# Attention scores as plain fp32 products in two row halves, and value products with high and low parts side by side

## The diff under test

Queries and keys aren't split any more: they are plain fp32 tiles, `qT` and `kT`, with an even and an odd head in the two row halves (the normalising step puts heads there in that order), and each score is one fp32 product of 64 rows. The two row halves write to two PSUM banks, `sc[0]` and `sc[1]`, which also serve as turn banks for transposes. The value tiles hold high and low part side by side as 128 columns (64 + 64), so a window unit's value product is two products of 512 columns. The halves of the result that come from the low parts land in rows 64 to 127; ScalarE copies them out (`y_half`), VectorE adds them to the high halves (`y_sum`), and the gate is multiplied in by a step of its own on GpSimd (`product`). Rings grow (raw 4 to 5, probabilities 4 to 5, scores 3 to 4), 3 zeroings of value tiles go, and the order texts of all engines but the DMA issuer are written anew.

```diff
-RAW_RING, W_RING, P_RING, S_RING = 4, 5, 4, 3
+RAW_RING, W_RING, P_RING, S_RING = 5, 5, 5, 4
 PE_TEXT = """
 ...
-mem.3.1 mem.4.0 mem.4.1 mem.5.0 mem.5.1 halo_keys@2 mem.6.0 mem.6.1 mem.7.0 mem.7.1 scores.0 g1.0.0 queries.1.0@2
+halo_keys@2 g0.4.0 g0.4.1 scores.0 g0.5.0 queries.1.1@1 g0.5.1 g0.6.0 scores.1 g0.6.1 g0.7.0 g0.7.1 queries.1.0@0
 ...
-o0.3.1 pv.7@2 p.8@1 scores.11 p.9@0 o1.3.0 o1.3.1 p.10@2 o0.4.0 o0.4.1 pv.9@1 p.11@0 o1.4.0 o1.4.1 o0.5.0 pv.11@2
-o0.5.1 o1.5.0 o1.5.1 o0.6.0 o0.6.1 o1.6.0 o1.6.1 o0.7.0 o0.7.1 o1.7.0 o1.7.1 end.0 end.1 end.2 end.3 end.4
+p.9@0 o0.3.0 p.8@1 o0.3.1 o1.3.0 o1.3.1 o0.4.0 p.10@1 pv.9@0 o0.4.1 o1.4.0 o1.4.1 p.11@1 o0.5.0 o0.5.1 o1.5.0 o1.5.1
+o0.6.0 pv.11@0 o0.6.1 o1.6.0 o1.6.1 o0.7.0 o0.7.1 o1.7.0 o1.7.1 end.0 end.1 end.2 end.3 end.4
 ...
+        def segment_scores(u, s):
+            width, per_bank = 512 // segments(u), segments(u) // 2
+            return sc[s // per_bank][:, s % per_bank * width:(s % per_bank + 1) * width]
 ...
+            def product(g, t):            # GpSimd
+                tiles, cols = y_tiles(g, t)
+                wait_y(pool, g, t)
+                for i in gates_of(g):
+                    pool.wait_ge(gate_set, count(DVE_ORDER, "gate", i))
+                pool.tensor_tensor(y[:, tiles, cols], y[:, tiles, cols], gate[:, tiles, cols], ALU.mult).then_inc(
+                    y_prod_pool, 1)
 ...
-                for a in range(2):
-                    rows = slice(64 * a, 64 * a + 64)
-                    last = act.activation(half_queries(slice(0, 64), g, t, a), heads(bank_of(f"queries.{g}.{t}")[rows, :]), ACT.Copy,
-                                          scale=gq[rows, 0:1])
-                last.then_inc(q_hi, 1)
+                act.activation(qT[:, g, t].rearrange("p c j q -> p j c q"),
+                               bank_of(name)[:].rearrange("p (j c q) -> p j c q", c=2, q=CHUNK), ACT.Copy,
+                               scale=gq[:, 0:1]).then_inc(free_sem(name), 1)
 ...
+            def half_outputs(u):          # ScalarE
+                wait_full(act, f"pv.{u}")
+                n = PAIRED.index(u)
+                if n >= 2:
+                    wait_read(act, f"pv.{PAIRED[n - 2]}")
+                act.activation(y_lows[y_rows(u), :], bank_of(f"pv.{u}")[64:128, :], ACT.Copy).then_inc(y_half, 1)
 ...
-            def queries_low(g, t):        # VectorE; keys_low, halo_keys_low and mem_keys_low go too
 ...
-                dve.tensor_tensor(y[:, tiles, cols], src, gate[:, tiles, cols], ALU.mult).then_inc(free_sem(name), 1)
+            def y_sum(u):                 # VectorE
+                name, rows = f"pv.{u}", y_rows(u)
+                dve.wait_ge(y_half, count(ACT_ORDER, "y_half", u))
+                for h in range(2):
+                    if u < WIN_UNITS:
+                        c, g = win_unit(u)
+                        to = y[64 * h:64 * h + 64, 4 * g:4 * g + 4, c * CHUNK:(c + 1) * CHUNK]
+                        hi = bank_of(name)[0:64, :].rearrange("p (k h n) -> p k h n", h=2, n=CHUNK)[:, :, h, :]
+                        lo = y_lows[rows, :].rearrange("p (k h n) -> p k h n", h=2, n=CHUNK)[:, :, h, :]
+                    ...
+                    last = dve.tensor_tensor(to, hi, lo, ALU.add)
+                last.then_inc(free_sem(name), 1)
 ...
-                    for s in range(4):
-                        for part in range(2):
-                            last = pe.matmul(sc[:, s * P:(s + 1) * P],
-                                             qS[:, g, t, 2 * s + c % 2].rearrange("p a q -> p (a q)"),
-                                             kS[:, part, slots, :], start=(part == 0), stop=(part == 1))
+                    for i in range(2):
+                        for a in range(2):
+                            rows = slice(64 * a, 64 * a + 64)
+                            last = pe.matmul(segment_scores(u, 2 * a + i),
+                                             qT[rows, g, t, c % 2, 2 * i:2 * i + 2, :].rearrange("p j q -> p (j q)"),
+                                             kT[rows, slots, :], start=True, stop=True)
 ...
-                    for hp in range(2):
-                        head = 2 * hp + a
-                        for part in range(2):
-                            last = pe.matmul(sc[:, hp * N_MEM:(hp + 1) * N_MEM], mq[:, head, t * P:(t + 1) * P],
-                                             mk[:, head, part, :], start=(part == 0), stop=(part == 1))
+                    for a in range(2):
+                        rows = slice(64 * a, 64 * a + 64)
+                        last = pe.matmul(segment_scores(u, a), mq[rows, k, t * P:(t + 1) * P], mk[rows, k, :], start=True, stop=True)
 ...
-                transposes(bank, un[:, t, :], 4).then_inc(turn_full[TURN[name][0]], 1)
+                transposes(bank, un[:, t, :], 2).then_inc(turn_full[TURN[name][0]], 1)
 ...
-                    for a in range(2):
-                        for part, v_part in PASSES:
-                            place = 2 * v_part + 1 - a
-                            last = pe.matmul(bank[:, 0:256].rearrange("d (s q) -> d s q", s=4),
-                                             v[:, place:place + 2, :].rearrange("p a d -> p (a d)"), p[:, part, :, a, :],
-                                             ...
+                    v = (vO if c % 2 else vE)[:, 2 * (c // 2) + g].rearrange("p a d -> p (a d)")
+                    for part in range(2):
+                        last = pe.matmul(bank[:], v, pT[:, slot(u, P_RING), part, :], start=(part == 0), stop=(part == 1))
 ...
-                            for part, v_part in PASSES:
+                            for part in range(2):
+                                last = pe.matmul(bank[:, hp * TOK:(hp + 1) * TOK].rearrange("d (t q) -> d t q", t=TILES),
+                                                 mv[:, kt, 2 * hp + a].rearrange("p a d -> p (a d)"),
 ...
```

More of the change, by code:

```diff
@@ L75 @@
-o0.5.1 o1.5.0 o1.5.1 o0.6.0 o0.6.1 o1.6.0 o1.6.1 o0.7.0 o0.7.1 o1.7.0 o1.7.1 end.0 end.1 end.2 end.3 end.4
+q0.6 q0.7 q1.0.0 q1.0.1 q1.1.0 q1.1.1 q1.2.0 keys.1@2 q1.2.1 q1.3.0 keys.0@3 q1.3.1 q1.4.0 q1.4.1 q1.5.0 q1.5.1 r@2
+q1.6.0 q1.6.1 q1.7.0 q1.7.1 queries.0.0@2 g0.0.0 g0.0.1 queries.0.1@3 g0.1.0 g0.1.1 g0.2.0 g0.2.1 g0.3.0 g0.3.1
+halo_keys@2 g0.4.0 g0.4.1 scores.0 g0.5.0 queries.1.1@1 g0.5.1 g0.6.0 scores.1 g0.6.1 g0.7.0 g0.7.1 queries.1.0@0
+mem.0.0 scores.2 p.0@1 mem.0.1 mem.1.0 mem.1.1 mem.2.0 mem.2.1 mem.3.0 p.1@0 pv.0@1 mem.3.1 scores.3 mem.4.0 mem.4.1
@@ new lines @@
+mem.5.0 pv.1@1 mem.5.1 scores.4 mem.6.0 mem.6.1 mem.7.0 p.2@0 mem.7.1 scores.5 g1.0.0 p.3@1 g1.0.1 g1.1.0 scores.6
+g1.1.1 g1.2.0 pv.3@1 g1.2.1 pv.2@0 g1.3.0 g1.3.1 g1.4.0 scores.7 mem_keys.0@0 g1.4.1 g1.5.0 g1.5.1 g1.6.0 p.5@1 g1.6.1
+p.6@0 g1.7.0 g1.7.1 g2.0 g2.1 p.4@1 g2.2 g2.3 g2.4 g2.5 mem_keys.1@1 g2.6 pv.4@0 pv.6@1 scores.8 g2.7 o0.0.0 pv.5@0
+scores.9 o0.0.1 o1.0.0 o1.0.1 p.7@0 o0.1.0 o0.1.1 scores.10 o1.1.0 o1.1.1 o0.2.0 pv.7@1 o0.2.1 scores.11 o1.2.0 o1.2.1
+p.9@0 o0.3.0 p.8@1 o0.3.1 o1.3.0 o1.3.1 o0.4.0 p.10@1 pv.9@0 o0.4.1 o1.4.0 o1.4.1 p.11@1 o0.5.0 o0.5.1 o1.5.0 o1.5.1
@@ L95 @@
[L95 to L99, removed]
@@ new lines @@
+halo_norm w_lo.16 sums.4 x_var.2 variance.4 norm.5 negated.0 w_lo.17 w_lo.18 norm.4 recip.0 negated.1 w_lo.19 z.0
+w_lo.20 z.1 gate.0 recip.1 p_lo.0 halo_values_lo gate.1 negated.2 w_lo.21 y_sum.0 p_lo.1 negated.3 w_lo.22 recip.2
+y_sum.1 negated.4 recip.3 w_lo.23 sums.6 variance.6 negated.5 mem_values_lo.0 norm.6 w_lo.24 p_lo.3 sums.7 p_lo.2
+y_lo.0.0 variance.7 mem_values_lo.1 negated.6 y_sum.2 y_sum.3 w_lo.25 recip.5 recip.6 negated.7 w_lo.26 y_lo.0.1
+w_lo.27 recip.4 recip.7 z.2 p_lo.5 z.3 norm.7 w_lo.28 gate.2 p_lo.4 gate.3 p_lo.6 w_lo.29 y_sum.4 negated.8 z.4
@@ L102 @@
+w_lo.30 y_sum.5 y_sum.6 negated.9 gate.4 w_lo.31 p_lo.7 y_lo.1.0 negated.10 recip.9 recip.8 w_lo.32 recip.10
+negated.11 y_sum.7 recip.11 w_lo.33 p_lo.8 p_lo.9 y_lo.1.1 w_lo.34 p_lo.10 y_sum.9 w_lo.35 p_lo.11 y_sum.11 y_lo.2.1
+y_lo.2.0
 """
 POOL_TEXT = """
[L104 to L106 removed]
+minus_dist x_power.0 power.1 power.0 power.2 power.3 x_power.1 halo_power power.5 x_power.2 power.4 normalise.0
@@ L107 @@
+normalise.1 normalise.2 product.0.0 normalise.3 power.6 power.7 product.0.1 normalise.5 normalise.6 normalise.4
+normalise.7 product.1.0 normalise.9 normalise.8 normalise.10 product.1.1 normalise.11 product.2.1 product.2.0
 """
@@ L117 @@
 POOL_UNITS = [i[0] for name, i in POOL_ORDER if name == "w_lo"]
+PAIRED = [i[0] for name, i in PE_ORDER if name == "pv"]
 SCORED = [i[0] for name, i in PE_ORDER if name == "scores"]
-TURN_BANKS, LONE_BANK = 3, 2
+TURN_BANKS, LONE_BANK, HALO_BANK = 4, 2, 3
 def turn_slots():
@@ L190, in encoder_layer @@
         h_raw = sb("halo_raw", [P, 2 * P])
[L193 to L202, removed]
+        qT = sb("qT", [P, KV_HEADS, TILES, 2, GROUP // 2, CHUNK])
+        mk = sb("mk", [P, 2, N_MEM])
+        kT = sb("kT", [P, KV_HEADS * (CHUNKS + 1), CHUNK])
```

(108 more changed lines are left out.)

173 lines of the change are left out of this document (73 added, 100 removed).

## The program it belongs to

```python
u = rms_norm(x, norm_g[i]) @ w_in[kind][j]
u_mix, u_memq, u_gate = jnp.split(u, [MIXER_IN[kind], MIXER_IN[kind] + MEM_WIDTH], axis=-1)
# window: q, k normed per head
logits = jnp.einsum('bnqkgd,bnskd->bnkgqs', q, kb) * HEAD_DIM ** -0.5
logits = logits - slopes[:, :, None, None] * dist
m = jnp.maximum(jnp.max(logits, axis=-1, keepdims=True), sink_f)
p = jnp.exp(logits - m)
p = p / (jnp.sum(p, axis=-1, keepdims=True) + jnp.exp(sink_f - m))
out = jnp.einsum('bnkgqs,bnskd->bnqkgd', p, vb)
# memory: the same with 256 keys, no sink, softmax
y = jnp.concatenate([y_mix, y_mem], axis=-1) * jax.nn.silu(u_gate)
x = x + y @ w_out[i]
```

## The kernel as it stood

| | |
|---|---|
| median of 3 runs | 148.94 us (148.76 to 150.15) |
| profiled execution, its time | 149.24 us |
| its span on the slowest core (core 1) | 146.4 us |
| spans of the eight cores | 144.4 to 146.4 us |
| PE busy | 137.0 us (94%), 834 matmul records |
| PEld busy (weight loads) | 119.7 us (82%) |
| DVE busy | 115.7 us (79%) |
| ACT busy | 99.2 us (68%) |
| POOL busy | 37.5 us (26%) |
| DMA queue 1 | 24.93 MB, 55.0% of 16 engines |

### One profiled run, no edit

The page is one execution under the profiler, slowest core; times in us unless marked ns, Lnnn a source line. Parts: engine busy times, 40 slices in busy tenths (PEclk is TensorE's granted clock), DMA queues, the critical chain, the costliest instruction groups (busy, mean ns, idle before and its releaser), DMA issues. The chain is left out here.

```text
span 146.4 us, 2568 instructions; the slowest of 8 cores (144.4 to 146.4 us)
## 1 busy us (share of the span) xinstructions
PE 137.0 (94%) x834; PEld 119.7 (82%) x834; DVE 115.7 (79%) x262; ACT 99.2 (68%) x214; POOL 37.5 (26%) x54
## 2 busy tenths in 40 slices
PE   7968999997999999899999999999999988999992
PEld 7745888885789999688799899999888867988881
DVE  0376884559999899999989999999999997752053
ACT  5276664849998999994596888894688878340000
POOL 8500000048083007200052554420052245100000
PEclk9999999999999999999999999999999999999999
DMA  5799999999988995495862440413443100000025
GB/s 122 178 350 303 321 300 323 294 252 339 220 212 271 359 360 182 143 281 170 254 204 98 143 137 16 143 20 128 143 142 103 46 0 2 0 0 4 0 104 182
DMA packets 8732, 25.08 MB, mean 171 GB/s; under 512 B 1232, under 2 KB 2000, under 8 KB 8720
## 3 DMA queue, kind: packets, MB, share of 16 engines
q1 hardware_dynamic: 8720, 24.93, 55.0%
HBM read 23.87 MB, written 1.05 MB: 170 GB/s over the span
## 5 line engine op out<-in xcount | busy, mean ns | idle before, releaser
L697 DVE TENSOR_TENSOR w_split<-raw,w_split 128x1024 fp32r<-128x1024 f32 (+1 forms) x34 | 39.1, 1161 | 4.5 <-ACT w_split L521 3.9
L521 ACT ACTIVATE w_split<-raw 128x1024 fp32r<-128x1024 f32 x30 | 31.6, 1056 | 6.2 <-DMA raw<-in_w 3.6
L1017 PE MATMUL acc<-xn,w_split 128*128 128x256 f32 x240 | 32.1, 286 | 0.0
L1017 PEld LDWEIGHTS acc<-xn,w_split 128*128 128x128 f32 x240 | 29.8, 191 | 0.1
L1049 PE MATMUL acc<-w_split,y_split 128*128 128x512 f32 (+1 forms) x120 | 29.3, 390 | 0.0
L1049 PEld LDWEIGHTS acc<-w_split,y_split 128*128 128x128 f32 x120 | 21.3, 188 | 3.9 <-issue 0.2
L490 POOL TENSOR_TENSOR p_score<-p_score,rinv 128x512 f32<-128x512 f32 x12 | 14.2, 1190 | 30.7 <-DVE rinv L888 30.7
L656 ACT ACTIVATE p_score<-p_score,nmax 128x129 f32<-128x129 f32 (+1 forms) x40 | 16.5, 414 | 5.7 <-DVE nmax L881 5.6
L480 POOL TENSOR_TENSOR ur<-uvar,half 128x8 f32<-128x8 f32 (+1 forms) x8 | 14.7, 1851 | 20.4 <-DVE uvar L756 16.2
L990 PE MATMUL turn<-w_split,xn 128*128 128x512 f32 x48 | 11.7, 396 | 0.0
L979 PE MATMUL acc<-w_split,xn 128*128 128x512 f32 x48 | 11.7, 391 | 0.0
(11 more groups left out here) (112 smaller groups left out, 210.1 us busy)
## 6 DMA issues: line engine op xcount, KB each, us to landing
raw<-in_w SPq DMA_DIRECT2D x30, 512.0 KB, 5.1
raw<-in_w SPq DMA_DIRECT2D x4, 256.0 KB, 5.8
y<-in_w SPq DMA_DIRECT2D x2, 512.0 KB, 10.9
x_tok<-in_x SPq DMA_DIRECT2D x2, 512.0 KB, 17.0
y<-in_memT SPq DMA_DIRECT2D x4, 256.0 KB, 9.0
gate<-in_mem SPq DMA_DIRECT2D x2, 512.0 KB, 9.0
gate<-in_xT SPq DMA_DIRECT2D x3, 320.0 KB, 9.2
out<-x_tok SPq DMA_DIRECT2D x3, 256.0 KB, 2.2
```

The source lines that it names most:

```text
L521: act.activation(ws[:, j % W_RING, 0, :], unit_place(j), ACT.Copy).then_inc(w_hi, 1)
L697: dve.tensor_tensor(ws[:, j % W_RING, 1, cols], unit_place(j)[:, cols], ws[:, j % W_RING, 0, cols].bitcast(F32), ALU.subtract).then_inc(w_ ...
L1017: last = pe.matmul(bank[:, i * TOK:(i + 1) * TOK], weights(j, b, slice(first_col + i * P, first_col + (i + 1) * P)), x_part(k, a, slice(0, ...
```

## Timing with the edit

The kernel now needs 4.7% less time.

| | before | after |
|---|---|---|
| median | 149.49 us (148.76 to 150.15, 4 runs) | 142.56 us (141.89 to 142.96, 4 runs) |
| ratio | | 0.953, 95% interval 0.946 to 0.960 |
| profiled execution, its time | 149.24 us | 142.21 us |
| its span on the slowest core | 146.4 us | 140.4 us |
| spans of the eight cores | 144.4 to 146.4 us | 139.4 to 140.4 us |

A forecast was written before the change was run, and what follows sets the result against it. TensorE was taken as the bound, with VectorE also full from 100 to 110 us. Scores -2, values -3.6, transposes -0.5 and waits +1.5 summed to -4.6 us, forecasting 144.3 us, range 139.5 to 149.8.

The forecast's parts named there:

- TensorE is the bound: Where the change acts: from 100 to 110 us TensorE is busy for all 10.00 us, and VectorE too.
- work taken from it mostly leaves the end: TensorE never rests long enough to hide an off-path gain, so what is taken from it should mostly shorten the kernel.
- the sign: Window from 100 to 110 us: VectorE is busy for all 10.00 us, as TensorE is.
- both engines must get less work: From 100 to 110 us: TensorE and VectorE must both be relieved for the time to fall.
- VectorE loses 5 us and so doesn't take over: VectorE: loses queries' low parts (6.0 us), gating (4.1) and keys' low parts, gains additions (8); some 5 us less.
- 2 us less for scores: Window and memory scores: neighbouring products in different row halves and banks overlap; full overlap 2.5 us less, 2 taken.
- in series 6.1 us more: Scores without overlap: window 11.5 us and memory 5.8 us, 6.1 us more than today.
- The prediction's way to a slower kernel: Scores: row halves don't overlap, each fp32 record costs 0.18 us; +3.5 us, 152.4 us; slower by over 1% 0.13.
- 3.6 us less for the value products: Value products on TensorE: from 10.6 us to 4.9 us for the window and 2.1 us for memory.
- 0.5 us for the transposes: TensorE: four fewer transposes of memory keys give some 0.5 us.
- 1.5 us of waits for the longer way to the last operand of the output: From a value product through copy, addition, product and split to the output's last operand: may cost 1.5 us in waits.
- 6.1 were counted: TensorE's relief in the sum: 2 us from scores, 3.6 from value products, 0.5 from transposes.

The follow-up runs named there:

- both cuts together: Kernel before without the third value product and without VectorE's work on the queries' low parts: 146.02 us, ratio 0.976 (0.971 to 0.982).

## Afterwards

### Why the time was right and the account of it only half

**What made the kernel faster.** The change took 6.9 us off 149.5 us, and two things came together: less work on TensorE and VectorE, and a new order of the steps with what goes with it. The first is shown. With both engines cut by about as much as the change cuts them but in the old order, the kernel before came down by only 3.1 us (ratio 0.980, 0.972 to 0.987; the change has 0.953, 0.946 to 0.960). TensorE was busy for 132.4 us and VectorE for 111.8 us there, against 133.1 and 111.0 us in the changed kernel. So less work explains some 3 to 4 us. The rest, again some 3 to 4 us, is known by subtraction only. It is idle time of TensorE, 12.4 us with the cuts in the old order and 7.3 us in the changed kernel, and everything else that the change does can have a share in it: the new order, the larger rings, the second score bank and fourth bank for transposes, the gate products on GpSimd. None of these was tried apart.

**What the new order does.** In the timeline of TensorE the first score products move from 70.1 to 54.3 us, and the attention's VectorE work starts with them. These are the first scores of the kernel before and of the one after:

```profile
70.14 1.08 PE L1101 MATMUL sc<-k_split,q_split 128*128 128x128 f32 x8
```

```profile
54.33 0.71 PE L1104 MATMUL sc<-kT,qT 64*128 64x128 f32 x8
```

And this is the last value product with the projection behind it, before:

```profile
129.04 1.58 PE L1196 MATMUL turn<-pT,mv 128*128 128x256 f32 x12
130.45 12.47 PE L1049 MATMUL acc<-w_split,y_split 128*128 128x512 f32 x57
```

and after:

```profile
126.24 1.11 PE L1192 MATMUL turn<-pT,mv 128*128 128x256 f32 x8
127.19 9.74 PE L1048 MATMUL acc<-w_split,y_split 128*128 128x512 f32 x45
```

Before, attention is pressed into the 59 us from 70 to 129, VectorE is full there (9.89 to 10.00 us of 10 from 80 to 120), and of the 57 projection records kept for the end 33 need nothing of the last unit. Afterwards attention has 72 us, 12 of those 33 have moved in between its steps, and from 100 us on TensorE is busy for 10.00 us of every 10 up to its last product.

**The prediction said that TensorE is the bound and that work taken from it mostly leaves the end. This step was wrong.** Without the third value product (its groups 10.4 to 7.6 us) the time of the kernel before can't be told from what it was (ratio 0.9985, 0.994 to 1.003). Without that and the second score product of each window pair, 6.2 us by the groups, it fell by 1.6 us. What was freed became gaps: with the third value product gone, TensorE's busy time from 110 to 120 us fell from 9.73 to 8.55 us while VectorE stayed at 10.00. Busy 94% of the span did not make TensorE the bound. The prediction had read the sign, VectorE at 10.00 of 10 us, and said that both engines must get less work; that part held, since both cuts together gave 3.5 us where the two alone gave 0.2 and 2.0. But it then priced TensorE's relief at its full length, and with both engines relieved in the old order 6.4 us less in TensorE's groups gave 3.1 us, about half.

**It said that VectorE loses 5 us and so doesn't take over.** The size was right (115.7 to 111.0 us), the reading not: VectorE already held part of the time in the old order. Its work on the queries' low parts, cut from 6.0 to 0.9 us, gave 2.0 us with TensorE untouched, no less than any cut of TensorE alone; and 5.9 us of VectorE work put back into the changed kernel cost 5.3 us.

**It took 2 us less for scores, from row halves that overlap, and in series 6.1 us more. The overlap is there in some form, but the size was wrong: what is left of it is some 0.3 us.** The scores' groups fell by 2.7 us (11.2 to 8.5 us), which looks like a hit. But those groups don't hold what the products cost their neighbours. Counted from the starts of the records, with the extra time of the record ahead and the one behind, the window scores went from 8.0 to 6.7 us and the memory scores from 2.3 to 3.3 us. TensorE's whole busy time agrees: it fell by 3.9 us, and the value products and transposes account for nearly all of that.

How the products run can be read from the trace. A split score product was two records of 0.112 us each at 128 columns. A plain fp32 product over 64 rows is two records as well, but they start in pairs, two within 7 ns, one pair every 0.112 us. So a product's time inside the group is halved. Going into and out of these products costs about 0.4 us a group (0.84 us measured against 0.45 us for four pairs), and with twelve groups that is nearly 5 us by estimate. The page "TensorE: Matmul & The Clock Gate" of the Trainium skill, section "Part 3: Packing small matmuls — row/col tiling", says that products at different row positions of the array run at the same time. The trace agrees in that two 64-row records start within 7 ns, but it doesn't tell in which rows each of the two lies. The order of the halves has no part in it: with both products of one half ahead of those of the other the kernel took 142.69 us where the changed one took 142.66 us, and the records still started in pairs. The prediction's way to a slower kernel priced an fp32 record at 0.18 us, the mean of the 24 warm-up records. That mean mixes two paces: on the profiled core 14 of them are 0.213 us apart and the rest 0.112 us.

**It took 3.6 us less for the value products and 0.5 us for the transposes.** Measured: 3.2 us (10.4 to 7.2) and 0.6 us (5.1 to 4.5). Both hold as work. As time the value products' relief alone is worth next to nothing in the old order (ratio 0.9985 without the third value product).

**It took 1.5 us of waits for the longer way to the last operand of the output.** The way did get longer: VectorE waits 2.9 us for the copied halves and 1.6 us for the split of `y`. But of the 45 projection records behind the last value product 21 need nothing of it. They keep TensorE busy from 127.19 to 131.98 us, and VectorE's last split of `y` ends at 131.34 us, 0.6 us before it is needed. TensorE's list of waits shows none on that way. The term was 0, by a small margin.

**Why the sum came out near all the same.** -4.6 us was forecast and -6.9 measured. Some 3 to 4 us came from less work where 6.1 were counted, nothing was lost on waits where 1.5 were, and some 3 to 4 us came from the order and the rest of the change, which was not in the sum at all. The first error has the opposite sign of the other two. That they left the time inside the range is luck.

### What to carry to other kernels

When two engines are both near full in a stretch, no cut of one alone shows what the stretch is worth: cutting the busier-looking one by 6.2 us gave 1.6 us here. Look in windows for the engine whose busy time stays at 10.00 of 10 while the other has small gaps, and ask in which stretch the work that is taken away lies. Steps in a fixed order may have to be placed anew after such a relief: here about half of the gain was missing without the new order and what came with it. A change of a product's form is priced with its neighbours, by the engine's whole busy time and not by its own group. And a load added to an engine tells less than one taken away: both engines of the changed kernel returned about nine tenths of what was added to them (3.5 of 3.9 us and 5.3 of 5.9 us).

### What was not expected of the hardware

- 64-row fp32 records of 128 columns started in pairs, two within 7 ns (14 ns with the row halves in turn), and a pair took 0.112 us; over 128 rows one such record took 0.112 us by itself.
- Going into and out of the 64-row products cost about 0.4 us a group: the projection record ahead took 0.21 us in place of 0.12, the one behind 0.22 in place of 0.12, and two of the steps within the group 0.1 us more than the others. Why was not tried. At 256 columns this made the memory scores dearer than the split ones (3.3 against 2.3 us with their neighbours' extra time).
- The fp32 warm-up records at the start came 0.213 us apart and later 0.112 us. On the profiled core of the kernel before, 14 had started by 3.97 us, and the other ten within the next 1.1 us:

```profile
1.03 3.21 PE L1205 MATMUL turn<-ones 128*128 128x128 f32 x14 [1.03 <-POOL xss L457]
1.03 4.33 PE L1205 MATMUL turn<-ones 128*128 128x128 f32 x24 [1.03 <-POOL xss L457]
```

The trace's first entry of a granted clock, 1.00, begins at 3.96 us on this core; on the profiled core of the changed kernel it begins at 4.36 us and the pace changes at 4.38 us. On core 0 of the changed kernel it begins only at 6.88 us, behind the warm-up, and all 24 records came 0.213 us apart. So the 1.00 that the windows print ahead of the first entry rests on no entry, and the pace there, about half, fits the lower of the clock's two levels (1.2 against 2.4 GHz).
